# Expert stage of a two-block transformer kernel: subtractions of the U chunks on VectorE, one-hot columns on ScalarE, GpSimd left with the gathers

**Trace summary.** The page is one execution under the profiler, slowest core; times in us unless marked ns, Lnnn a source line. Parts: engine busy times, 40 slices in busy tenths (PEclk is TensorE's granted clock), DMA queues, the critical chain, the costliest instruction groups (busy, mean ns, idle before and its releaser), DMA issues.

```text
span 3017.3 us, 39483 instructions
## 1 busy us (share of the span) xinstructions
PE 2722.7 (90%) x14380; PEld 2191.9 (73%) x14380; DVE 2070.9 (69%) x3362; ACT 1317.4 (44%) x2414; POOL 1330.6 (44%) x846
## 2 busy tenths in 40 slices
PE   7999999998989999998999987776988889889897
PEld 6776688885778888897886544444777777778786
DVE  2165444315776324594267999975699999999998
ACT  4255322224675533456343434433444444444444
POOL 3212344440000044431443339986646556556664
PEclk9999999999999999999999998887899999999999
DMA  4111233333320133212348998876789989899995
GB/s 149 52 36 62 70 97 97 98 105 121 136 70 22 48 93 97 77 50 87 95 135 333 342 361 306 298 271 247 270 309 342 339 297 352 316 324 344 338 350 211
DMA packets 155070, 584.43 MB, mean 194 GB/s; under 512 B 16960, under 2 KB 51200, under 8 KB 119184
## 3 DMA queue, kind: packets, MB, share of 16 engines
q1 hardware_dynamic: 103872, 282.62, 27.7%
q0 software_dynamic: 36864, 268.45, 23.8%
q10 hardware_dynamic: 14160, 31.04, 2.9%
HBM read 556.82 MB, written 25.25 MB: 193 GB/s over the span
## 4 chain that ended last, share of the span: by engine, by line
PE 50%; DVE 21%; issue 18%; ACT 8%; DMA 1%; POOL 0%; ACTq 0%; DVEq 0%; SPq 0%; PEldq 0%; PEld 0%; POOLq 0%
PE ps L657 12%; PE ps L658 12%; PE ps L659 12%; DVE arena L2814 4%; PE ps L1427 3%; DVE h_all L2883 3%; ACT h_r L2115 2%; ACT w_hi L2115 2%; PE ps L1343 2%; DVE w_hi_f L2824 1%; PE ps L811 1%; DVE slot_r L2895 1%; DVE ring_r L2895 1%; ACT hgel L2186 1%; DVE h_all L2814 1%
## 5 line engine op out<-in xcount | busy, mean ns | idle before, releaser
L2911 POOL TENSOR_TENSOR ring_r<-ring,w_hi 128x1024 fp32r<-128x1024 f32 x171 | 416.1, 2434 | 1037.9 <-ACT w_hi L1470 921.2
L657 PE MATMUL ps<-hi_r,w_hi 128*128 128x512 f32 (+1 forms) x1640 | 603.0, 368 | 28.1 <-DVE low_r L2341 7.1
L659 PE MATMUL ps<-hi_r,ring_r 128*128 128x512 f32 (+1 forms) x1608 | 574.2, 357 | 0.0
L658 PE MATMUL ps<-slot_r,w_hi 128*128 128x512 f32 (+1 forms) x1416 | 499.9, 353 | 0.0
L657 PEld LDWEIGHTS ps<-hi_r,w_hi 128*128 128x128 f32 x1640 | 314.1, 192 | 90.2 <-issue 26.8
L1470 ACT ACTIVATE w_hi<-ring 128x1024 fp32r<-128x1024 f32 x171 | 180.6, 1057 | 417.1 <-PE ps L659 411.3
L659 PEld LDWEIGHTS ps<-hi_r,ring_r 128*128 128x128 f32 x1608 | 306.5, 191 | 43.7
L2983 POOL DMA_INDIRECT arena<-in_experts,arena x190 | 257.5, 1355 | 128.1 <-PE ps L1427 92.4
L658 PEld LDWEIGHTS ps<-slot_r,w_hi 128*128 128x128 f32 x1416 | 271.5, 192 | 42.2 <-issue 6.5
L2814 DVE SCALAR_TENSOR_TENSOR arena<-arena 128x1024 f32<-128x1024 f32 x106 | 296.5, 2797 | 0.0
L658 PE MATMUL ps<-slot_r,h_r 128*128 128x256 f32 (+1 forms) x764 | 244.9, 321 | 0.0
(11 more groups left out here) (445 smaller groups left out, 6644.3 us busy)
## 6 DMA issues: line engine op xcount, KB each, us to landing
ring<-in_weights SPq DMA_DIRECT2D x211, 512.0 KB, 3.5
ring<-in_dense_u SPq DMA_DIRECT2D x65, 512.0 KB, 6.7
arena<-in_experts SPq DMA_DIRECT2D x65, 512.0 KB, 5.8
ring<-in_experts SPq DMA_DIRECT2D x63, 512.0 KB, 5.4
arena<-in_dense_u SPq DMA_DIRECT2D x63, 512.0 KB, 7.0
gate_rows<-arena SPq DMA_DIRECT2D x16, 1024.0 KB, 9.2
arena<-gate_rows SPq DMA_DIRECT2D x16, 1024.0 KB, 12.5
h_rest<-h_all ACTq DMA_DIRECT2D x2, 2048.0 KB, 8.1
```

The source lines that it names most:

```text
L657: mm(out, x[0], y[0], start=start, stop=False)
L658: mm(out, x[0], y[1], start=False, stop=False)
L659: return mm(out, x[1], y[0], start=False, stop=stop)
L2911: g_.tensor_tensor(low, raw, w_hi[:, n % PAIR].bitcast(F32), ALU.subtract).then_inc(w_ready, 1)
```

**Starting point.**

| | before |
|---|---|
| median of 3 runs | 3021.01 us |
| profiled execution | 3019.18 us, span 3017.3 us |
| PE busy (matmul) | 2722.7 us, 90% |
| DVE busy | 2070.9 us, 69% |
| ACT busy | 1317.4 us, 44% |
| POOL busy | 1330.6 us, 44% |
| DMA | 584.43 MB, mean 194 GB/s |

**Computes.**

```python
def _peer(x, w_pq, sub_keys, expert_u, expert_v):
    ...
    idx = jnp.take_along_axis(cand_i, pos, axis=-1)
    gate = jax.nn.softmax(best_s.astype(jnp.float32), axis=-1).astype(x.dtype)
    ...
    def block(args):
        xt, it, gt = args
        u = expert_u[it]
        h = jax.nn.gelu(jnp.einsum('td,tkd->tk', xt, u), approximate=False)
        v = expert_v[it]
        return jnp.einsum('tk,tkd->td', gt * h, v)
```

**Change tried.** Three moves. The low part of each U chunk (128x1024, 128 of them) goes from POOL to DVE, between the value sum and the low part of V. The 64 groups of one-hot columns go from POOL to ACT: in place of four comparisons, four operations |iota - column| of 128x128 and one operation relu(1 - x) over all 512 columns. POOL then only starts gathers, with no other work between them. The sets called WHOLE, of steps that would skip the split, are empty, so those branches are never taken and SPLIT_AT[c] is c; they are left out of the diff below.

```diff
             def first_layer(n):
...
-                pe.wait_ge(w_ready, BY_DVE - (CONV1 - CONV0) - (VLOW1 - VLOW0) + n + 1)
+                high = d_high[SPLIT_AT[c] % 4]
+                pe.wait_ge(v_low_dve, VLOW1 - VLOW0 + SPLIT_AT[c] + 1)
...
@@ scalar
+            def hot_columns(q):
+
+                a, b, rows_, cols, gate_of = hot(q)
+                act.wait_ge(s["tok_out"], 5 + 4 * q // P)
+                if q == 0:
+                    act.wait_ge(chunk_done, CHUNKS)
+                if q >= 3:
+                    act.wait_ge(s["gate_mm"], q - 2)
+                for i in range(4):
+                    apart = fn(b[:, i, :], iota, ACT.Abs, scale=-1.0, bias=cols[:, i:i + 1])
+                link(apart)
+                fn(b, b, ACT.Relu, scale=-1.0, bias=iota[:, 1:2]).then_inc(s["hot_col"], 1)
...
                 if pair in CHOICE_AT:
                     take_choice(CHOICE_AT[pair])
+                for q in HOT_AT.get(pair, ()):
+                    hot_columns(q)
...
@@ vector
+            def dense_low(kind, n):
+
+                if n not in WHOLE[kind]:
+                    c = CHUNK_OF[kind, n]
+                    dve.wait_ge(hi_ready, CHUNKS + SPLIT_AT[c] + 1)
+                    v.tensor_tensor(d_low[c % 8], d_raw[c % 8], d_high[SPLIT_AT[c] % 4].bitcast(F32), ALU.subtract).then_inc(v_low_dve, 1)
+
+            dense_low("u", 0)
+            dense_low("u", 1)
             scale_out(0)
...
                 if n:
                     value_sum(n - 1)
+                if n + 2 < STEPS_D:
+                    dense_low("u", n + 2)
                 if n < STEPS_D:
-                    c = CHUNK_OF["v", n]
-                    dve.wait_ge(hi_ready, CHUNKS + c + 1)
-                    v.tensor_tensor(d_low[c % 8], d_raw[c % 8], d_high[c % 4].bitcast(F32), ALU.subtract).then_inc(v_low_dve, 1)
+                    dense_low("v", n)
...
@@ gpsimd
-            def hot_columns(q):
-
-                a, b, rows_, cols, gate_of = hot(q)
-                if q == 0:
-                    pool.wait_ge(chunk_done, CHUNKS)
-                if q % 32 == 0:
-                    pool.wait_ge(s["tok_out"], 5 + 4 * q // P)
-                if q >= 3:
-                    pool.wait_ge(s["gate_mm"], q - 2)
-                for i in range(4):
-                    last = g_.tensor_scalar(b[:, i, :], iota, cols[:, i:i + 1], None, ALU.is_equal)
-                last.then_inc(s["hot_col"], 1)
-
-            def dense_low(n):
-
-                c = CHUNK_OF["u", n]
-                pool.wait_ge(hi_ready, CHUNKS + c + 1)
-                g_.tensor_tensor(d_low[c % 8], d_raw[c % 8], d_high[c % 4].bitcast(F32), ALU.subtract).then_inc(w_ready, 1)
-
-            iota = const("iota")
-            for e in range(PAIRS + 2):
+            for e in range(PAIRS + 4):
                 if e == 6:
                     pool.wait_ge(s["gain_set"], DT)
                     pool.wait_ge(h_moved, 48)
                 gather(e)
-                if e % 2 and e >= UV0:
-                    for q in HOT_AT.get((e - UV0 + 1) // 2, ()):
-                        hot_columns(q)
-            for pair in range((PAIRS + 2 - UV0) // 2 + 1, PHASE1):
-                for q in HOT_AT.get(pair, ()):
-                    hot_columns(q)
-            dense_low(0)
-            gather(PAIRS + 2)
-            dense_low(1)
-            gather(PAIRS + 3)
-            for n in range(STEPS_D):
-                if n + 2 < STEPS_D:
-                    dense_low(n + 2)
-                if n + 4 < STEPS_D:
-                    gather(PAIRS + n + 4)
+            for n in range(STEPS_D - 4):
+                gather(PAIRS + n + 4)
```

More of the change, by code:

```diff
@@ L447, in build @@
         a_parts = [h_r[:, 2 * DT + 4 * i:2 * DT + 4 * i + 4, :] for i in range(3)]
+        a_whole = [flat_h[:, 2 * DT * P + 4 * P * i:2 * DT * P + 4 * P * i + DN] for i in range(3)]
         a_full = [flat_h[:, 3584 + DN * i:3584 + DN * i + DN] for i in range(2)]
@@ L454, in build @@
         CHUNK_OF = {of: c for c, of in enumerate(DENSE_ORDER)}
+        WHOLE = {"u": frozenset(), "v": frozenset()}
+        SPLIT = [c for c, (kind, n) in enumerate(DENSE_ORDER) if n not in WHOLE[kind]]
+        SPLIT_AT = {c: i for i, c in enumerate(SPLIT)}
+        HALVED = [n for n in range(STEPS_D) if n not in WHOLE["v"]]
+        HALVED_TO = [sum(m <= n for m in HALVED) for n in range(STEPS_D)]
         H_BANK = [6, 7] + [(6, 0, 1)[(_s - 2) % 3] for _s in range(2, STEPS_D)]
@@ L1357, in first_layer @@
                     pe.wait_ge(s["d_gelu"], n - 2)
-                pe.wait_ge(w_ready, BY_DVE - (CONV1 - CONV0) - (VLOW1 - VLOW0) + n + 1)
+                high = d_high[SPLIT_AT[c] % 4]
+                pe.wait_ge(v_low_dve, VLOW1 - VLOW0 + SPLIT_AT[c] + 1)
                 for k in range(DT):
-                    last = three(ps[:, H_BANK[n], 0:DN], [d_high[c % 4][:, k, :], d_low[c % 8][:, k, :]],
+                    last = three(ps[:, H_BANK[n], 0:DN], [high[:, k, :], d_low[c % 8][:, k, :]],
                                  [x[:, k, D0:D0 + DN] for x in (hi2, parts(3))], k == 0, k == DT - 1)
@@ L1366, in second_layer @@
                 c = CHUNK_OF["v", n]
-                pe.wait_ge(s["a_low"], n + 1)
-                pe.wait_ge(v_low_dve, VLOW1 - VLOW0 + n + 1)
-                v2 = [x.rearrange("p k m -> p (k m)") for x in (d_high[c % 4], d_low[c % 8])]
+                if n in WHOLE["v"]:
+                    pe.wait_ge(s["a_set"], n + 1)
+                    pe.wait_ge(*dense_landed(c))
+                    v1 = d_raw[c % 8].rearrange("p k m -> p (k m)")
+                else:
+                    pe.wait_ge(s["a_low"], HALVED_TO[n])
+                    pe.wait_ge(v_low_dve, VLOW1 - VLOW0 + SPLIT_AT[c] + 1)
+                    v2 = [x.rearrange("p k m -> p (k m)") for x in (d_high[SPLIT_AT[c] % 4], d_low[c % 8])]
                 for u, t in enumerate(DENSE):
                     for half in range(2):
+                        if n in WHOLE["v"]:
+                            last = mm(ps[:, Y_BANK[t] + half, :], a_whole[n % 3][:, u * P:u * P + P],
+                                      v1[:, half * 512:half * 512 + 512], start=False, stop=n == STEPS_D - 1)
+                            continue
                         last = three(ps[:, Y_BANK[t] + half, :], [a_parts[n % 3][:, 2 * i + u, :] for i in range(2)],
@@ L2107, in dense_upper @@
                 c = CHUNK_OF[kind, n]
+                if n in WHOLE[kind]:
+                    return
+                at = SPLIT_AT[c]
                 act.wait_ge(*dense_landed(c))
-                if c == 0:
+                if at == 0:
                     act.wait_ge(s["gate_mm"], DN // 4)
-                if c == 2:
+                if at == 2:
                     act.wait_ge(s["resid"], 1)
-                if c >= 4:
-                    act.wait_ge(chunk_done, CHUNKS + c - 3)
-                fn(d_high[c % 4], d_raw[c % 8], ACT.Copy).then_inc(hi_ready, 1)
+                if at >= 4:
+                    act.wait_ge(chunk_done, CHUNKS + SPLIT[at - 4] + 1)
+                fn(d_high[at % 4], d_raw[c % 8], ACT.Copy).then_inc(hi_ready, 1)
+            iota = const("iota")
             for n in range(2):
@@ L2178, in _ @@
                     dense_upper("u", n + 2)
[L2179 to L2182, removed]
+                if n not in WHOLE["v"]:
+                    act.wait_ge(s["a_set"], n + 1)
+                    if n >= 3:
+                        act.wait_ge(chunk_done, CHUNKS + CHUNK_OF["v", n - 3] + 1)
+                    fn(a_parts[n % 3][:, 0:2, :], a_full[n % 2].rearrange("p (a b) -> p a b", b=P), ACT.Copy).then_inc(s["a_hi"], 1)
                 e, g = PAIRS + n, buffer(PAIRS + n)[0]
@@ L2877, in _ @@
                         dve.wait_ge(gate_back, 16 * (b + 1))
-                    if n < 2:
+                    product = a_full[n % 2]
+                    if n < 3:
                         dve.wait_ge(s["resid"], 1)
-                    else:
-                        dve.wait_ge(s["a_hi"], n - 1)
+                    if n in WHOLE["v"]:
+                        product = a_whole[n % 3]
+                        if n >= 3:
+                            dve.wait_ge(chunk_done, CHUNKS + CHUNK_OF["v", n - 3] + 1)
+                    elif n >= 2 and HALVED_TO[n - 2]:
+                        dve.wait_ge(s["a_hi"], HALVED_TO[n - 2])
                     dve.wait_ge(s["d_gelu"], n + 1)
-                    v.tensor_tensor(a_full[n % 2].rearrange("p (g t) -> p g t", t=GROUP),
+                    v.tensor_tensor(product.rearrange("p (g t) -> p g t", t=GROUP),
                                     gelu_out[n % 2].rearrange("p (g t) -> p g t", t=GROUP),
@@ L2886, in _ @@
                     dot(PAIRS + n, LAST_GATHERED).then_inc(s["dots"], 1)
-                    dve.wait_ge(s["a_hi"], n + 1)
-                    v.tensor_tensor(a_parts[n % 3][:, 2:4, :], a_full[n % 2].rearrange("p (a b) -> p a b", b=P),
```

(11 more changed lines are left out.)

**Effect.** Change in run time: -5.4%.

The changed kernel takes 2855.8 us (median of 4 runs, 2854.65 to 2860.18) against 3019.8 us for the kernel before (4 runs), a ratio of 0.9458 with a 95% interval of 0.9442 to 0.9475: 164 us, or 5.4%, faster. The forecast was 2921 us, between 2865 and 2975: right in direction, too small by 64 us, and outside its range by 9 us.

The account below looks back on a forecast made before the run. DVE was taken to set the dense steps, with PE's work and the DMA rate bounding the gain; 70 us there plus 30 us in phase 1 made 100 us, giving 2921 us, between 2865 and 2975.

Parts of the forecast that it names:

- this hold: Dense steps: POOL's subtraction holds DVE's two-operand instruction back by 2.2 us a step; a dot product takes 3.42 us, not 1.22.
- that the gathers' writes slow the dot product: Dense steps: DVE keeps 3.42 us and gets 1.23 us more in 128 steps, 157 us; time 3178 us; slower: chance 0.05.
- the bound of the dense steps: Dense steps: PE's share and DMA rate keep a step above 0.90 of its length, 5.9 us; 0.55 us a step, 70 us.
- The term that was too small: phase 1: Phase 1: one-hot columns no longer stand behind POOL's gathers, which wait for PE's buffers; ACT has room; 30 us won.
- The forecast's price for a group of columns on ACT: Phase 1: ACT gains at most eight times 386 ns, 3.1 us, probably about 2, for each of 64 groups.

**Why the forecast was right in direction and too small.**

**The main cause.** POOL's subtraction of two 128x1024 tensors held up the next two-operand instruction of DVE until it ended, some 2.2 us in a dense step, on the engine that set the step. The move took that hold away and cost DVE one more subtraction of 1.2 us, and the dense steps fell from 854 to 746 us. With the low parts of U alone put back on POOL they took 855 us again and the kernel 2966 us, 111 us more. With a useless two-operand subtraction added behind each gather, which no data depends on, the kernel took 3088 us, 232 more. The forecast read this hold from one timeline, and it stood: the time that a dot product took beyond 1.22 us was waiting, and the wait ended with POOL's instruction. What the trace alone left open, that the gathers' writes slow the dot product, fell with the useless subtraction: the gate product was held in its place, and the dot product ran at 1.21 us while the gathers went on.

The Trainium skill says in "GPSIMD Engine Reference", section 1, Specifications, that the engine's SBUF interfaces are "Shared with VectorE (contention with DVE instructions in a 2-port perf mode or with two SBUF inputs)". The traces agree: beside POOL's useless subtraction two-input instructions were held, while one-input searches kept their 0.41 us. They add the size: held to POOL's end (2.2 us) where POOL's instruction has two operands, for 0.83 us where the useless instruction had one, with which the kernel took 2922 us, 66 more than the changed one. A one-input TENSOR_SCALAR of 128x32 was held too (2.35 us in place of 0.17); no run here shows in which mode it ran.

**The step that failed: the bound of the dense steps.** The forecast held that a step could not fall below 0.90 of its length, 5.9 us, since the DMA queues moved 326 GB/s and the busiest slice of the page 361, and counted 0.55 us a step, 70 us, a little less than even that bound leaves. It fell by 0.85 us on average, 108 us in all. The 361 GB/s were the most that the kernel before had asked for, and no ceiling: the changed kernel moved 401 GB/s over 200 us. The right bound was beside it in the same sentence: PE's work, put at 5.7 us, is 5.62 us in the steps that it now sets without a gap, and 6.52 - 5.62 = 0.90 us is what a step without top-k work gained at the median. The 39 steps around top-k work are longer in both kernels and gained about 0.7 us each. That the mean step after, 5.87 us, lies by the forecast's 5.9 is chance: the forecast's is for a step without top-k work, and the mean has the longer steps in it. DVE itself was relieved by more than was forecast: its work for a step fell to 5.28 us and not 5.5, since the two subtractions together take 2.27 us of its queue and not twice 1.23, and the value sum before them lost a gap. The 0.34 us by which this is below PE's step is not collected.

The Trainium skill, "DMA: Bandwidth & Descriptors", section "Where 436 GB/s comes from", puts one core's share of HBM at about 358 GB/s, says that this binds transfers from HBM, and puts the limit of the ports at 435; it also names a transfer measured at 425. The 401 GB/s measured here, with one core at work, are above the first and below the others; the measurement decides.

**The term that was too small: phase 1.** The forecast said that columns and gathers come apart, and put this at 30 us without working out how much of the chain it removes; phase 1 gave 51. The chain can be read in the timelines of the kernel before, one of the last pairs, PE and then POOL (L1427 sums the gathered V rows, L1343 multiplies the one-hot groups):

```profile
2057.42 2.83 PE L1427 MATMUL ps<-con,arena 128*128 128x512 f32 x4
2060.08 1.88 PE L1427 MATMUL ps<-arena 128*128 128x512 f32 x4
2065.77 1.71 PE L1343 MATMUL ps<-w_hi_f 128*128 128x128 f32 x8 [3.81 <-issue]
2068.07 2.05 PE L1343 MATMUL ps<-w_hi_f,arena 128*128 128x128 f32 x8 [0.60 <-issue]
2070.41 2.04 PE L1343 MATMUL ps<-w_hi_f,arena 128*128 128x128 f32 x8 [0.29 <-issue]
2072.25 3.96 PE L1427 MATMUL ps<-arena 128*128 128x512 f32 x8
```
```profile
2060.52 1.51 POOL L2983 DMA_INDIRECT con<-in_experts,arena  x1 [5.05 <-PE ps L1427]
2062.34 0.94 POOL L2983 DMA_INDIRECT arena<-in_experts,arena  x1 [0.30 <-PE ps L1427]
2063.31 2.35 POOL L2996 TENSOR_SCALAR w_hi_f<-con,n_all 128x128 f32<-128x128 f32 x4
2065.65 4.66 POOL L2996 TENSOR_SCALAR arena<-con,n_all 128x128 f32<-128x128 f32 x8
```

PE ends a sum, POOL waits for that buffer to start two gathers, then makes three groups of columns of 2.35 us, and PE waits for each before it may start the next sum: everything in series, 12.8 us a pair on average over the last nine. In the changed kernel ACT makes columns while PE sums, and the nine pairs from 54 to 63 take 80.5 us in place of 115.4. ACT now sets that pace, busy 78.90 of 80 us. The forecast's price for a group of columns on ACT, 3.1 us at most and probably about 2, was right: four operations of 386 ns and one of 722 overlap to 1.92 us a group. The stretch (PE, PE weight load, DVE, ACT and POOL busy, granted clock, DMA share, GB/s):

```profile
1983.00:2063.00 80.00, 61.80 (x276) 38.65 (x276) 60.86 (x199) 78.90 (x191) 17.01 (x16) 0.96 0.85 332
```

With the columns on POOL again but ahead of the gathers, the kernel took 2889 us, 33 us more than the changed one. Two thirds of what phase 1's last 18 pairs had gained (33 of 49 us) stayed, so that in these pairs the place in the queue was the larger part, and POOL's time for the columns the rest. But 12 us more were lost behind phase 1, nearly all in the first dense step, which waits for the gate matrix; of the 53 us that the move of the columns is worth to the whole kernel, the place in the queue alone gives about 20, if the two moves add up.

**What to carry to other kernels.**

A duration in the trace is not a price: where one instruction takes 3.4 us in one stage and 1.2 in another, look for an instruction of a neighbour engine that ends just one undisturbed duration before it does. The difference may then be a wait that the neighbour's work costs, and adding useless work to the neighbour tests it. An engine that looks half idle can therefore be the one that slows the limiting engine, and giving its work to the limiting engine can win. For the bound behind the one removed, take the work that must be done (PE's here), not the highest rate that the old kernel happened to reach; and work that stands in an in-order queue behind a wait is paid with that wait.

**What was not expected of the hardware.**

An elementwise POOL instruction of 128x1024 with one tensor operand also held DVE, but only at its start: 0.83 us of the 2.85 us, with the next DVE instruction at full speed beside the rest. Beside the 128x128 comparisons of phase 1 the dot products kept a mean of 1.22 us.

TensorE's granted clock was higher where PE waited less. Over pairs 54 to 63 its mean was 0.78 in the kernel before, with PE busy 81.48 of 116 us, and 0.96 in the changed one, with PE busy 61.80 of 80 us; eight FP32 matmuls of a one-hot group took 2.05 us in the first, 1.13 us in the second. The stretch of the kernel before, then two rows of the changed kernel's PE (L1443 sums V rows, L1349 multiplies a one-hot group):

```profile
2002.00:2118.00 116.00, 81.48 (x282) 55.10 (x281) 69.64 (x202) 39.25 (x72) 83.64 (x120) 0.78 0.61 226
```
```profile
2020.24 1.98 PE L1443 MATMUL ps<-con,arena 128*128 128x512 f32 x4 [2.78 <-ACT arena L2181]
...
2024.20 1.13 PE L1349 MATMUL ps<-w_hi_f 128*128 128x128 f32 x8 [0.26 <-issue]
```

The mean lies between the two levels of 1.2 and 2.4 GHz (0.5 and 1.0), so the engine ran for a part of that stretch at the lower one. The groups before the last overlap POOL's next columns; the last one makes about 0.9 us a pair, by estimate 8 of phase 1's 51 us over these nine pairs. Some of the V sums ran slower as well (2.83 us for four matmuls against 1.98), so this is no upper bound; the clock's part was not tried apart.
